# Two-block sequence model on one core: other steps for the MLA query tiles, and two of four GLA heads scanned backward first

### What does this kernel compute?

```python
def attention_blocks(q, k, v):      # MLA; per block of queries
    s = jnp.einsum('bqhrd,bkhd->bhrqk', qi, k) * scale
    p = jax.nn.softmax(s, axis=-1)
    return jnp.einsum('bhrqk,bkhe->bqhre', p, v)

def step(s, inp):                   # GLA; one chunk of one head
    qc, kc, vc, gc = inp
    bc = jnp.cumsum(gc, axis=2)
    o_inter = (qc * exp(bc)) @ s
    ...
    return exp(blast) * s + (kc * exp(blast - bc)).T @ vc, o_inter + a @ vc

of, sf = gla_chunk_scan(q, k, v, gf, s0f)
ob, sb = gla_chunk_scan(flip(q), flip(k), flip(v), flip(gb), s0b)
o = of + flip(ob)                   # then RMS norm per head, * silu(gate), @ w_out
```

### Which lines change?

In the MLA attention the transposes and the lower parts of the query tiles move to other steps, VectorE takes the lower part ahead of the rotation in a step that has both, and the weight splits move from steps 5 and 7 to steps 9 and 13. In the scan heads 0 and 1 go forward first and heads 2 and 3 backward first; what went by direction goes by first or second half. The output stage takes tiles 2, 1, 3, 0 in place of 3, 2, 1, 0, with the norm's sums in two parts of two tiles in place of three and one.

```diff
-    PRODUCT_AT, TURN_AT, COPY_AT, ROTATE_AT, LOWER_AT = {1: 3, 2: 4, 4: 5}, {0: 2, 3: 3, 5: 4, 7: 5}, {1: 3, 2: 4, 4: 5}, {2: 3, 3: 4, 5: 5}, {0: 2, 4: 3, 6: 4, 8: 5}
+    PRODUCT_AT, TURN_AT, COPY_AT, ROTATE_AT, LOWER_AT = {1: 3, 2: 4, 4: 5}, {1: 2, 3: 3, 5: 4, 7: 5}, {1: 3, 2: 4, 4: 5}, {2: 3, 3: 4, 5: 5}, {1: 2, 3: 3, 5: 4, 7: 5}
...
@@ act_mla_attention
-            if s == 5 or s == 7 and g < 3:
+            if s == 9 or s == 13 and g < 3:
                 self.act_split(q)
...
@@ dve_mla_attention
+            if s in self.LOWER_AT:
+                self.dve_group_turn(q, g, "uq", self.LOWER_AT[s])
             if s in self.ROTATE_AT:
                 self.dve_group_token(q, g, T + self.ROTATE_AT[s])
-            if s in self.LOWER_AT:
-                self.dve_group_turn(q, g, "uq", self.LOWER_AT[s])
             if n <= s < n + 4:
                 next(following)
-            if s == 5 or s == 7 and g < 3:
+            if s == 9 or s == 13 and g < 3:
                 self.dve_split(q)
...
-    CHUNKS = [(0, ch, ch == XT - 1) for ch in range(XT)] + [(1, ch, ch == 0) for ch in reversed(range(XT))]
+    FORWARD = [(0, ch, ch == XT - 1) for ch in range(XT)]
+    BACKWARD = [(1, ch, ch == 0) for ch in reversed(range(XT))]
+
+    def chunks(self, h):
+
+        return self.FORWARD + self.BACKWARD if h < 2 else self.BACKWARD + self.FORWARD
...
@@ pe_scan
-                self.full[b] = [(S.o_both if d else S.o_first, (h, ch))]
+                self.full[b] = [(S.o_both if n >= XT else S.o_first, (h, ch))]
...
@@ act_scan
-            elif step == "out" and d == 0:
+            elif step == "out" and n < XT:
...
@@ dve_scan
-            elif step == "out" and d:
+            elif step == "out" and n >= XT:
...
-                if (h, ch) == (GH - 1, 1):
+                if (h, n) == (GH - 1, 2 * XT - 2):
                     self.dve_output_mean(q, 0)
...
-    LATE = (3, 2, 1, 0)
+    LATE = (2, 1, 3, 0)
...
@@ output_sums
-        return self.tiny[:, GH:XT * GH] if part == 0 else self.tiny[:, 0:GH]
+        sums = self.tiny[:, 0:XT * GH].rearrange("p (t h) -> p t h", t=XT)
+        return sums[:, 1:3, :] if part == 0 else sums[:, 0:XT:3, :]
...
@@ dve_output_mean
-        for t in ((3, 2, 1), (0,))[part]:
+        for t in ((2, 1), (3, 0))[part]:
...
@@ dve_gla_output
-                if self.LATE[n + 1] == 0:
+                if n + 1 == 2:
                     self.dve_output_root(q, 1)
```

More of the change, by code:

```diff
@@ L3237, in chunk_start @@
         yield h, "times", n
-        if not self.CHUNKS[n][2]:
+        if not self.chunks(h)[n][2]:
             yield h, "keys", n
@@ L3253, in head_steps @@
             yield [step]
-        for n in range(len(self.CHUNKS)):
-            live = [self.chunk_end(h, n)] + ([self.chunk_start(h, n + 1)] if n + 1 < len(self.CHUNKS) else [])
+        for n in range(2 * XT):
+            live = [self.chunk_end(h, n)] + ([self.chunk_start(h, n + 1)] if n + 1 < 2 * XT else [])
             while live:
@@ L3281, in kd_free, with before_chunk @@
         m -= 2
-        d, ch, _ = self.CHUNKS[m if m < XT - 1 else m + 1]
+        d, ch, _ = self.chunks(h)[m if m < XT - 1 else m + 1]
         q.wait_ge(self.S.state_product, (h, d, ch))
-    def before_chunk(self, n):
-        d, ch, _ = self.CHUNKS[n]
+    def before_chunk(self, h, n):
+        d, ch, _ = self.chunks(h)[n]
         if d == 0:
@@ L3293, in pe_scan @@
         for h, step, n, b in self.scan:
-            d, ch, last = self.CHUNKS[n]
+            d, ch, last = self.chunks(h)[n]
             if step == "gate":
@@ L3311, in pe_scan @@
                 q.wait_ge(S.a_masked, (h, n))
-                q.wait_ge(S.state, (h, d, self.before_chunk(n)))
+                q.wait_ge(S.state, (h, d, self.before_chunk(h, n)))
                 self.pe_bank(q, b)
@@ L3349, in act_scan @@
                     q.e.activation(self.Qh[h][n % 2], cc[:, 0:P], ACT.Exp, scale=-inv, bias=tcol).then_inc(*S.scan_exp.of(("qh", h, n)))
-                if (h, n) == (GH - 1, len(self.CHUNKS) - 1):
+                if (h, n) == (GH - 1, 2 * XT - 1):
                     self.act_gate_silu(q, self.LATE[0])
@@ L3418, in dve_scan @@
                 q.wait_ge(S.o_product, (h, n))
-                self.dve_state(q, d, h, ch, b, self.before_chunk(n))
-    LATE = (3, 2, 1, 0)
+                self.dve_state(q, d, h, ch, b, self.before_chunk(h, n))
+    LATE = (2, 1, 3, 0)
     def gla_output(self):
@@ L3503, in pool_gla_output @@
         S = self.S
-        q.wait_ge(S.o_both, (GH - 1, 0))
-        q.wait_ge(S.state, (GH - 1, 1, 1))
+        for h in range(GH):
+            q.wait_ge(S.o_both, (h, self.chunks(h)[-1][1]))
         q.e.dma_start(self.final_row[:, :], self.ins["final_g_2"].partition_broadcast(P)).then_inc(*S.row_load.of("final"))
```

### What does the profiler show before the change?

How to read it: one execution, slowest core, us unless ns; L and a number is a source line. 1 busy time by engine, 2 the same in 40 slices (tenths; PEclk the granted TensorE clock), 3 DMA queues, 4 the chain that set the end, 5 groups by cost and what they waited for, 6 DMA issues and landing times.

```text
span 2487.1 us, 31895 instructions
## 1 busy us (share of the span) xinstructions
PE 2383.8 (96%) x12806; PEld 1923.9 (77%) x12806; DVE 1272.8 (51%) x2606; ACT 1019.9 (41%) x1865; POOL 339.9 (14%) x410
## 2 busy tenths in 40 slices
PE   8999999999999999999999999999999999999987
PEld 7767777877777867777787877788778777788756
DVE  5464665543343545466543433543665666543585
ACT  4444323433232344433343322343555554373672
POOL 1012000100000102200100000400223425000320
PEclk9999999999999999999999999999999999999999
DMA  5212223334433222222233343321000102132111
GB/s 173 93 56 74 83 77 102 96 117 142 161 103 126 73 91 69 76 69 93 85 129 134 119 166 123 132 63 39 27 1 19 35 18 95 43 102 93 35 60 51
DMA packets 108146, 214.11 MB, mean 86 GB/s; under 512 B 11337, under 2 KB 22456, under 8 KB 107872
## 3 DMA queue, kind: packets, MB, share of 16 engines
q1 hardware_dynamic: 95936, 172.51, 20.8%
q0 software_dynamic: 12064, 39.57, 4.9%
HBM read 207.81 MB, written 4.24 MB: 85 GB/s over the span
## 4 chain that ended last, share of the span: by engine, by line
PE 82%; DVE 9%; ACT 5%; issue 2%; POOL 1%; DMA 1%; SPq 0%; DVEq 0%; ACTq 0%; POOLq 0%
PE ps L762 24%; PE ps L764 22%; PE ps L763 22%; DVE w_lo L735 2%; PE ps L2650 2%; PE ps L2671 2%; ACT w_hi L724 1%; PE ps L2072 1%; PE ps L2522 1%; PE ps L1354 1%; PE ps L1376 1%; PE ps L1727 1%; PE ps L1364 1%; PE ps L1715 1%; PE ps L919 1%
## 5 line engine op out<-in xcount | busy, mean ns | idle before, releaser
L735 DVE TENSOR_TENSOR w_lo<-w_stage,w_hi 128x1024 fp32r<-128x1024 f32 (+4 forms) x328 | 378.0, 1194 | 533.6 <-ACT w_hi L724 531.3
L724 ACT ACTIVATE w_hi<-w_stage 128x1024 fp32r<-128x1024 f32 (+4 forms) x328 | 313.5, 1005 | 449.1 <-PE ps L764 448.7
L762 PE MATMUL ps<-hx_hi,w_hi 128*128 128x512 f32 (+2 forms) x1080 | 427.9, 396 | 2.7 <-DVE hx_lo L899 2.7
L763 PE MATMUL ps<-hx_lo,w_hi 128*128 128x512 f32 (+2 forms) x1080 | 415.6, 385 | 0.0
L764 PE MATMUL ps<-hx_hi,w_lo 128*128 128x512 f32 (+2 forms) x1080 | 415.4, 385 | 0.0
L762 PEld LDWEIGHTS ps<-hx_hi,w_hi 128*128 128x128 f32 (+1 forms) x1080 | 202.2, 187 | 59.5 <-issue 19.0
L764 PEld LDWEIGHTS ps<-hx_hi,w_lo 128*128 128x128 f32 (+1 forms) x1080 | 202.1, 187 | 42.8
L763 PEld LDWEIGHTS ps<-hx_lo,w_hi 128*128 128x128 f32 (+1 forms) x1080 | 202.5, 188 | 40.8 <-issue 1.4
L762 PE MATMUL ps<-w_hi,hx_hi 128*128 128x512 f32 (+2 forms) x576 | 215.9, 375 | 0.0
L764 PE MATMUL ps<-w_hi,hx_lo 128*128 128x512 f32 (+2 forms) x576 | 208.0, 361 | 0.0
L763 PE MATMUL ps<-w_lo,hx_hi 128*128 128x512 f32 (+2 forms) x576 | 207.9, 361 | 0.0
(11 more groups left out here) (455 smaller groups left out, 4161.8 us busy)
## 6 DMA issues: line engine op xcount, KB each, us to landing
w_stage<-in_w_ff SPq DMA_DIRECT2D x64, 1024.0 KB, 5.3
w_stage<-in_w_in SPq DMA_DIRECT2D x44, 1024.0 KB, 5.0
ada_stage<-in_ada_w POOLq DMA_DIRECT2D x24, 1024.0 KB, 5.7
w_stage<-in_gla_w_in SPq DMA_DIRECT2D x12, 1024.0 KB, 5.2
w_stage<-in_w_out SPq DMA_DIRECT2D x8, 1024.0 KB, 5.1
w_stage<-in_mla_w_in SPq DMA_DIRECT2D x6, 1024.0 KB, 5.3
w_stage<-in_w_proj_att SPq DMA_DIRECT2D x4, 1024.0 KB, 5.0
w_stage<-in_w_proj_mlstm SPq DMA_DIRECT2D x4, 1024.0 KB, 5.1
```

The lines of the kernel that those rows point to most:

```text
L724: q.e.activation(hi[:, k, :], self.staged(i)[:, k, :], ACT.Copy).then_inc(*S.w_hi.of(part))
L735: q.e.tensor_tensor(lo[:, k, :], self.staged(i)[:, k, :], hi[:, k, :].bitcast(F32), ALU.subtract).then_inc(*S.w_lo.of(part))
L762: e.matmul(out, a[0], b[0], start=start, stop=False)
L763: e.matmul(out, a[0], b[1], start=False, stop=False)
```

### How long did it take before?

| | |
|---|---|
| time, median of 3 runs (lowest to highest) | 2488.15 us (2487.43 to 2489.4) |
| the profiled execution: its own time / span in the profile | 2489.54 us / 2487.1 us |
| TensorE busy in the span | 2383.8 us (96%) |
| VectorE / ScalarE / GpSimd busy | 1272.8 / 1019.9 / 339.9 us |
| TensorE, VectorE busy from 1872 to 1931 us (attention of the second group, later steps) | 55.93, 36.13 of 59.00 us |
| TensorE, VectorE busy from 2400 to 2420 us (end of the scan) | 15.24, 18.49 of 20.00 us |

### What was predicted before the run?

TensorE was taken to bound the kernel, standing still in the MLA part because VectorE's steps are badly ordered. Terms: 10 + 4 + 6 - 4 - 1 = 15 us gained, so 2473 us, range 2464 to 2483.

### What happened to the run time?

Faster: a run takes 0.66% less time than it did.

The kernel after takes 2473.98 us (median of 4 runs, 2472.17 to 2474.21) where the kernel before took 2487.93 us beside it: a ratio of 0.9934, 95% interval 0.9921 to 0.9947, some 14 us and surely faster. The profiled execution took 2473.81 us, its span is 2471.6 us.

The account below looks back on a forecast made before the run.

Parts of the forecast that it names:

- TensorE's wait for the lower part of the tile before: MLA attention: lower part ahead of the rotation and split gone from step 5 take 10 of 12.9 us away.
- The first late transpose turned one step later: Start of an attention group: 1.1 us of scores go into the rotated tile's wait; 4 of 4.5 us gone.
- The clock: TensorE in the attention: half clock behind long waits, 1.7 and 3.4 us in two groups; about 6 us given back.
- The weight splits in the late steps 9 and 13: Attention: splits still take VectorE and ScalarE over 1 us each, where the pipeline has some slack; 4 us lost.
- The scan: Scan: each engine has the same work in every step, only with the other direction; no change.
- The output stage: Output stage: two tiles left to the last sums, so their root is wanted one tile earlier; 1 us lost.
- The way in which it might have become slower: Attention: lower part makes VectorE wait, late splits stall TensorE with its clock; 2494 us; slower given 0.05.

### Why the prediction of 15 us was right, and where its terms were off

The kernel became 14 us faster (ratio 0.9934, interval 0.9921 to 0.9947) where 15 us were forecast. The main cause is an order on VectorE: it now writes the lower part of a transposed query tile in the step of its transpose and ahead of the next rotation, so that TensorE's next transpose, which needs the same PSUM bank, no longer waits 2.85 to 3.84 us in each of four groups and no longer loses its clock behind that wait. Moved alone in the kernel before, this gave a ratio of 0.9966, 8.5 us; with the lower parts alone put back in the kernel after, the attention took 296.7 against 288.3 us, and the kernel a ratio of 0.9965 in place of 0.9934, 7.7 us.

The Trainium skill, "TensorE: Matmul & The Clock Gate", section "Architectural detail: the array is 16× 32×32, not 1× 128×128", says that ScalarE and VectorE are strict FIFO. The trace of before agrees: a lower part of 0.68 us started at 1865.19 us, though ScalarE had ended the upper part that it needs at 1860.97 us; a rotation and a split, begun at 1860.75 us, stood ahead of it.

The forecast took TensorE's waits for the lower part (12.9 us) and for a rotated tile (4.5 us) for nearly all of its lost time there; its waits in the attention sum to 25.6 us, so these are two thirds, before the clock is counted.

Point by point:

- **TensorE's wait for the lower part of the tile before: 10 of 12.9 us forecast to go.** All 12.9 us went; four waits of 0.30 or 0.31 us for the rotation took their place, and four of 0.24 us for a copy by ScalarE came new, so 10.7 us net. (These last, 1.0 us together, also came with the lower parts moved alone, and were gone with them put back.) The forecast named two reasons, the lower part in front and the split out of step 5. Only the first was needed: with the splits back in steps 5 and 7 the long waits stayed away and the attention took 289.3 us against 288.3.
- **The first late transpose turned one step later, behind 1.1 us of scores: 4 of 4.5 us of its wait forecast to go.** The waits of 1.41 or 1.42 us in groups 2 to 4 fell to 0.36 or 0.37, 3.2 us, and one of 0.39 us for an exponential in the first group went with them: 3.6 us. The 4.5 us hold only these three long waits, so 1.1 us in each makes 3.3 us and not 4; the fourth, 0.24 us, lies ahead of the attention and stayed. With that one transpose back in step 0, these waits returned in full and the attention was 4.8 us longer, so it did lie on the path.
- **The clock: 6 us forecast to come back.** 7.4 us: the attention is 14.8 us shorter and its waits 7.4; TensorE's busy time fell by 9.1 us for the same instructions, 7.4 of it in the attention and 1.4 in the output stage. The forecast had priced groups 2 and 4 alone, at 1.7 and 3.4 us; the first and the third fell to half clock too (0.59 from 1784.6 to 1792 us, 0.76 from 1946.8 to 1954).
- **The weight splits in the late steps 9 and 13: 4 us forecast to be lost, since the pipeline has some slack. This step failed.** TensorE lost 6.9 us: waits for VectorE's copy of the probabilities grew from 2.6 to 6.2 us, four for ScalarE's exponential, 4.4 us together, came new, and those for ScalarE's copy of the probabilities fell by 1.1. The chain is short and has no slack of that size:

```profile
1867.47 1.43 DVE L735 TENSOR_TENSOR w_lo<-w_stage,w_hi 128x768 fp32r<-128x768 f32 x2 [1.72 <-ACT w_hi L724]
1868.82 0.95 DVE L2749 TENSOR_REDUCE tiny<-ps 128x1 f32<-128x768 f32 x1
...
1869.99 0.90 ACT L2719 ACTIVATE mla_prob<-ps,tiny 128x768 f32<-128x768 f32 x1 [1.72 <-DVE tiny L2751]
...
1871.04 0.50 PE L762 MATMUL ps<-mla_kT_hi,mla_qT_hi 96*128 96x512 f32 x1 [0.88 <-ACT mla_prob L2719]
...
1876.99 1.29 DVE L735 TENSOR_TENSOR w_lo<-w_stage,w_hi 128x512 fp32r<-128x512 f32 x2 [1.35 <-ACT w_hi L724]
...
1878.20 0.42 DVE L2749 TENSOR_REDUCE tiny<-ps 128x1 f32<-128x256 f32 x1
...
1878.80 0.41 DVE L2765 COPY mla_probT<-ps 128x256 f32<-128x256 f32 x1
...
1879.35 0.85 PE L2650 MATMUL ps<-constant_columns,mla_prob 128*128 128x128 f32 x6 [1.40 <-DVE mla_probT L2765]
```

  The split (1867.47, 1.43 us) holds up the maximum, that the exponential (1869.99), that the scores (1871.04, idle 0.88 us before them); the second split (1876.99) holds up maximum and copy, and a transpose waits 1.40 us. A split costs this wherever it was tried: in steps 5 and 7, with the new order, the two made waits of 0.82 and 1.54 us. Moving them was worth about 1 us of the attention (289.3 against 288.3 us, one trace each; the intervals of the two kernels' times overlap).
- **The scan: no change forecast.** 348.5 against 348.6 us from the attention's end to the scan's last products; with the scan and output part alone the ratio was 1.0000 (0.9990 to 1.0010).
- **The output stage: 1 us forecast to be lost.** No loss showed. It was 1.5 us shorter in the trace after, but the runs do not tie that to the change: with the same new order of tiles the stage took 54.1 us in two traces and 55.9 in three, with the old one 55.6 to 56.4. The saving is matmuls at full clock behind one wait: after 1.61 us the next 9 us ran at a granted clock of 1.00, in the kernel before, after 1.96 us, at 0.81.

The way in which it might have become slower, VectorE waiting for the transpose and ScalarE's upper part in the same step, did not come: VectorE's idle time for the upper part ahead of the 22 lower parts was 7.6 us before and 8.0 after. The splits did stall TensorE, but by 0.9 to 1.7 us each.

In sum the attention gives 10.7 + 3.6 + 7.4 - 6.9 = 14.8 us against the 16 forecast for it. The mechanism of the gain was right; that the sum came within 1 us was in part luck, as the clock and the late splits were both sized too small and cancelled. The 1.5 us of the output stage, less 0.9 us more ahead of the attention, neither tied to the change by these runs, make it the 15.5 us of the two spans.

### What carries over to other kernels?

On an engine that works in program order, put a short operation that another engine's next step hangs on ahead of a longer one that is wanted later; here 0.7 us moved ahead of a rotation and a split, 3.7 us together, was worth 8.5 us with the clock that came back. Price a wait of TensorE with the clock that it loses: half of what the attention gained was clock. A bulk operation dropped into a chain of maximum, exponential and transpose cost 0.6 to 1.2 times its own 1.3 to 1.4 us in each of the steps that were tried, so a stage with idle engines may be a better place than another step; no run here tried one.

### What did the runs show of the hardware?

Whether TensorE fell to half clock (1.2 of 2.4 GHz) behind a short wait was not settled by the wait's length in these traces. All four waits of 2.85 us or more in the kernel before were followed by it (granted clock 0.59 to 0.76 over the next 6 to 7.4 us). Behind a wait of 1.73 or 1.74 us at one place of the fourth group the clock stayed up in two traces (1.00 over the next 7 us, in the kernel after and with the lower parts back) and fell in two (0.76 over 7 us, with the MLA part alone and with the first transpose back in step 0). With the lower parts back, four waits of 1.52 or 1.53 us were followed by half clock once. The Trainium skill, "TensorE: Matmul & The Clock Gate", section "What's actually happening", says that one kernel can have a different number of slow matmuls at its start from run to run. No run here shows that start by itself; these traces show a spread in mid-kernel, 1.00 or 0.76 behind the same wait. Such falls moved a stage by 1.4 us (the attention with the same MLA code, 288.3 and 289.7) and by 1.8 us (the output stage with the same code, 54.1 and 55.9), so a difference of that size between two traces needs a second trace, or the clock, beside it.
